# The first eight experts of a PEER block mixed by DVE in SBUF, with another order of the row buffers

## The diff under test

Buffers are taken in another order from the eighth expert on. The values of the first eight experts of the first block are scaled and summed by DVE into `early_sum` in SBUF, with no diagonal matrix and no matmul for them; the sum is added to the first tile's rows ahead of PE's sum. PE's first mixing waits until DVE's eight are done. DVE begins the second block's search before the first dot, with 15 steps placed by hand. The wait for the whole output projection stands ahead of the twelfth gather, no longer ahead of the eighth.

```diff
--- before.py
+++ after.py
@@ -35,7 +35,24 @@
 NBUF = 10
 OUT_ORDER = ((0, 0), (0, 1), (1, 0), (2, 0), (3, 0), (1, 1), (2, 1), (3, 1))
 OUT_BANK = (4, 5, 6, 7, 4, 5, 6, 7)
-DOTS_AT = {3: 2, 4: 3, 5: 2}
+ON_DVE = 8
+FIRST_RING = 7
+RING_ORDER = (0, 1, 2, 3, 7, 8, 9, 4, 5, 6)
+
+
+def row_buffer(m):
+
+    return m if m < FIRST_RING else RING_ORDER[(m - FIRST_RING) % NBUF]
+
+
+def last_in_buffer(m):
+
+    return max((j for j in range(max(0, m - NBUF), m) if row_buffer(j) == row_buffer(m)), default=None)
+
+
+def times_used(m):
+
+    return sum(row_buffer(j) == row_buffer(m) for j in range(m + 1))
 
 
 def outs_until(i, e):
@@ -165,6 +182,7 @@
         keys = part(192, [2 * HEADS, P])
         uv = [part(kb, [2, D]) for kb in (80, 88, 144, 152, 96, 104, 64, 72, 112, 120)]
         diag = part(168, [NDIAG, P])
+        early_sum = part(172, [D])
         x1T = part(176, [KD, P])
         qs = part(180, [2 * 256])
         qTs = part(182, [4, P])
@@ -326,6 +344,7 @@
         coef_ready = sem("coef_ready")
         diag_ready = sem("diag_ready")
         v_mixed = sem("v_mixed")
+        early_added = sem("early_added")
         values_added = sem("values_added")
         ln2_loaded = sem("ln2_loaded")
         ln2_var = sem("ln2_var")
@@ -462,11 +481,11 @@
 
 
             def gather(n, k):
-                b, use = (K * n + k) % NBUF, (K * n + k) // NBUF
+                b, before = row_buffer(K * n + k), last_in_buffer(K * n + k)
                 if k == 0:
                     pool.wait_ge(experts_found, n + 1)
-                if use:
-                    pool.wait_ge(v_mixed, K * n + k - NBUF + 1)
+                if before is not None:
+                    pool.wait_ge(v_mixed, before + 1)
                 pool.indirect_dma_start(uv[b].rearrange("p a d -> p (a d)"), None, peer_uv,
                                         bass.IndirectOffsetOnAxis(idxU[n % 2][:, k:k + 1], 0)
                                         ).then_inc(uv_gathered[b], 16)
@@ -478,7 +497,7 @@
                         pool.wait_ge(out_projected, outs_until(NT - 1, 0))
                     if n == 0 and k == 6:
                         pool.wait_ge(out_projected, outs_until(1, 1))
-                    if n == 0 and k == 7:
+                    if n == 0 and k == 11:
                         pool.wait_ge(out_projected, 2 * NT)
                     gather(n, k)
 
@@ -653,6 +672,8 @@
                 act.activation(ga16[:, one], acts[n % 2][:, one], ACT.Gelu_apprx_tanh).then_inc(acts_gelu, 1)
                 act.wait_ge(acts_gelu, m + 1)
                 act.activation(coef[:, one], ga16[:, one], ACT.Copy, scale=gates[n % 2][:, one]).then_inc(coef_ready, 1)
+                if m < ON_DVE:
+                    return
                 act.wait_ge(coef_ready, m + 1)
                 if m >= NDIAG:
                     act.wait_ge(v_mixed, m - NDIAG + 1)
@@ -966,11 +987,16 @@
                     pe.wait_ge(x_added, 2 * NT)
                 if head == 0 and k == 0 and tile >= 2:
                     pe.wait_ge(values_added, tile - 1)
-                pe.wait_ge(diag_ready, m + 1)
+                if m < ON_DVE:
+                    return
+                if m == ON_DVE:
+                    pe.wait_ge(v_mixed, ON_DVE)
+                pe.wait_ge(diag_ready, m + 1 - ON_DVE)
                 for e in range(2):
                     last = pe.matmul(PS[:, 4 + 2 * (tile % 2) + e], diag[:, m % NDIAG],
-                                     uv[m % NBUF][:, 1, 512 * e:512 * e + 512],
-                                     start=head == 0 and k == 0, stop=head == HEADS - 1 and k == K - 1)
+                                     uv[row_buffer(m)][:, 1, 512 * e:512 * e + 512],
+                                     start=head == 0 and k == (0 if tile else ON_DVE),
+                                     stop=head == HEADS - 1 and k == K - 1)
                 last.then_inc(v_mixed, 1)
 
             def step(n):
@@ -1420,21 +1446,36 @@
             def gate_values(n):
                 dve.wait_ge(exps_ready, n + 1)
                 if n >= 2:
-                    dve.wait_ge(diag_ready, K * (n - 1))
+                    dve.wait_ge(diag_ready, K * (n - 1) - ON_DVE)
                 link(dve.reciprocal(erec[:, :], esum[:, :]))
                 linked()
                 link(dve.tensor_scalar(gates[n % 2][:, :], ex, erec[:, 0:1], None, ALU.mult))
 
             def dot(n, k):
                 m = K * n + k
-                dve.wait_ge(uv_gathered[m % NBUF], 16 * (m // NBUF + 1))
-                dve.tensor_tensor_reduce(uv[m % NBUF][:, 0], uv[m % NBUF][:, 0], x1[:, n // HEADS], 1.0, 0.0,
+                b = row_buffer(m)
+                dve.wait_ge(uv_gathered[b], 16 * times_used(m))
+                dve.tensor_tensor_reduce(uv[b][:, 0], uv[b][:, 0], x1[:, n // HEADS], 1.0, 0.0,
                                          ALU.mult, ALU.add, acts[n % 2][:, k:k + 1]).then_inc(u_dotted, 1)
 
+            def mix_early(k):
+                dve.wait_ge(coef_ready, k + 1)
+                v = uv[row_buffer(k)][:, 1]
+                if k == 0:
+                    dve.tensor_scalar(early_sum, v, coef[:, 0:1], None, ALU.mult).then_inc(v_mixed, 1)
+                else:
+                    dve.wait_ge(v_mixed, k)
+                    dve.scalar_tensor_tensor(early_sum, v, coef[:, k:k + 1], early_sum, ALU.mult, ALU.add
+                                             ).then_inc(v_mixed, 1)
+
             def add_values(tile):
 
+                if tile == 0:
+                    dve.scalar_tensor_tensor(x1[:, 0], x1[:, 0], ALPHA, early_sum, ALU.mult, ALU.add
+                                             ).then_inc(early_added, 1)
+                    dve.wait_ge(early_added, 1)
                 dve.wait_ge(v_mixed, K * HEADS * (tile + 1))
-                dve.scalar_tensor_tensor(x1[:, tile], x1[:, tile], ALPHA,
+                dve.scalar_tensor_tensor(x1[:, tile], x1[:, tile], ALPHA if tile else 1.0,
                                          PS[:, 4 + 2 * (tile % 2):6 + 2 * (tile % 2)].rearrange("p a b -> p (a b)"),
                                          ALU.mult, ALU.add).then_inc(values_added, 1)
 
@@ -1463,15 +1504,44 @@
                 pass
             gate_values(0)
             dve.wait_ge(x1_ready, 2)
-            ahead, dotted = retrieval(1), 0
-            for s in range(2, 2 * NT):
-                mixed(s)
-                for _ in range(DOTS_AT.get(s, 0)):
-                    dot(0, dotted)
+            ahead = retrieval(1)
+
+            def search(steps):
+                for _ in range(steps):
                     next(ahead, None)
-                    next(ahead, None)
-                    dotted += 1
-            step(0, dotted, ahead)
+
+            mixed(2)
+            search(4)
+            mixed(3)
+            search(4)
+            dot(0, 0)
+            search(1)
+            mixed(4)
+            dot(0, 1)
+            search(1)
+            mix_early(0)
+            dot(0, 2)
+            search(1)
+            mix_early(1)
+            dot(0, 3)
+            search(1)
+            mixed(5)
+            mix_early(2)
+            dot(0, 4)
+            search(1)
+            mix_early(3)
+            dot(0, 5)
+            search(1)
+            mix_early(4)
+            mixed(6)
+            dot(0, 6)
+            search(1)
+            mix_early(5)
+            dot(0, 7)
+            mix_early(6)
+            mixed(7)
+            mix_early(7)
+            step(0, ON_DVE, ahead)
             for n in range(1, BLOCKS):
                 dve.wait_ge(x1_ready, 2 * (n // HEADS) + 2)
                 step(n)
```

## What the kernel has to compute

```python
x = layer_norm(DEEPNORM_ALPHA * x + mix, ln1_g[l], ln1_b[l])      # mix = merged @ w_o[l]
ffn = peer_layer(x, peer_w_q[l], peer_sub_keys[l], peer_u[l], peer_v[l])
x = layer_norm(DEEPNORM_ALPHA * x + ffn, ln2_g[l], ln2_b[l])

def block(xb):                                   # 128 tokens, in peer_layer
    ...                                          # 8 heads; for each the top 16 of 128 x 128 experts: e, gates
    u = peer_u[e]
    act = jax.nn.gelu(jnp.einsum('thkd,td->thk', u, xb).astype(jnp.float32))
    return jnp.einsum('thk,thkd->td', (gates * act).astype(xb.dtype), peer_v[e])
```

## Baseline

| | |
|---|---|
| median of 3 runs | 1775.29 us (1772.72 to 1775.65) |
| the profiled execution | 1778.49 us, its span 1776.7 us |
| PE, DVE, ACT, POOL busy | 87%, 67%, 41%, 39% of the span |
| gathers of expert rows | 541.10 MB in 512 indirect DMAs, 74.1% of the 16 DMA engines' span |
| median from the issue of a gather to its landing | 19.9 us |
| chain that ended last | DMA 42% (gathers 40%), PE 36%, DVE 13%, ACT 5% |

### One profiled run, no edit

How to read it: one execution, slowest core, us unless ns; L and a number is a source line. 1 busy time by engine, 2 the same in 40 slices (tenths; PEclk the granted TensorE clock), 3 DMA queues, 4 the chain that set the end, 5 groups by cost and what they waited for, 6 DMA issues and landing times.

```text
span 1776.7 us, 15381 instructions
## 1 busy us (share of the span) xinstructions
PE 1546.7 (87%) x4664; PEld 773.1 (44%) x4664; DVE 1195.6 (67%) x2617; ACT 725.9 (41%) x1880; POOL 698.7 (39%) x600
## 2 busy tenths in 40 slices
PE   6989899899999897988888888889888888979876
PEld 4886778676443332333333333324333333424222
DVE  7699647352668766677666666766766676666664
ACT  1322445220145544444444444544444444444443
POOL 4545422100254444443444444444444444444441
PEclk9999989999999999999999999999999999999999
DMA  6623412064599999999999999999999999999994
GB/s 190 125 60 63 131 36 95 13 226 201 206 418 421 421 421 421 422 421 421 421 421 422 421 422 421 421 422 421 421 422 421 414 421 421 405 422 420 418 422 203
DMA packets 126948, 591.25 MB, mean 333 GB/s; under 512 B 14848, under 2 KB 51840, under 8 KB 60160
## 3 DMA queue, kind: packets, MB, share of 16 engines
q0 software_dynamic: 75088, 541.10, 74.1%
q1 hardware_dynamic: 49952, 48.05, 8.8%
q10 hardware_dynamic: 1824, 1.11, 0.3%
HBM read 584.85 MB, written 4.19 MB: 332 GB/s over the span
## 4 chain that ended last, share of the span: by engine, by line
DMA 42%; PE 36%; DVE 13%; ACT 5%; issue 3%; POOL 1%; SPq 0%; DVEq 0%; POOLq 0%
DMA arena<-in_peer_uv,idxU 40%; PE PS L971 16%; DVE arena L1033 6%; PE PS L717 5%; PE PS L941 4%; DVE arena L1431 4%; PE PS L916 3%; DMA w_in_s<-in_w_in 2%; PE PS L904 2%; PE PS L847 1%; ACT arena L659 1%; POOL arena L470 1%; PE PS L827 1%; PE PS L808 1%; ACT arena L655 1%
## 5 line engine op out<-in xcount | busy, mean ns | idle before, releaser
L971 PE MATMUL PS<-arena 128*128 128x512 f32 x2048 | 992.8, 621 | 181.8 <-ACT arena L659 179.5
L470 POOL DMA_INDIRECT arena<-in_peer_uv,idxU x512 | 567.2, 1108 | 851.8 <-PE PS L971 674.9
L1431 DVE CUSTOM_DVE_ANT_0 arena<-arena 128x1024 f32<-128x1024 f32 x512 | 626.2, 1224 | 404.0 <-DMA arena<-in_peer_uv,idxU 404.0
L971 PEld LDWEIGHTS PS<-arena 128*128 128x128 f32 x2048 | 371.8, 194 | 768.4 <-ACT arena L659 421.4
L653 ACT ACTIVATE arena<-acts 128x1 f32<-128x1 f32 x512 | 103.5, 202 | 646.1 <-DVE acts L1431 645.2
L1033 DVE TENSOR_TENSOR arena<-arena 128x512 f32<-128x512 f32 (+12 forms) x227 | 208.9, 934 | 52.4 <-ACT arena L591 32.4
L659 ACT ACTIVATE arena<-sq,arena 128x128 f32<-128x128 f32 x512 | 205.4, 401 | 17.2
L655 ACT ACTIVATE arena<-arena,gates 128x1 f32<-128x1 f32 x512 | 150.9, 295 | 17.0
L422 POOL TENSOR_TENSOR w_lo<-w_in_s,w_hi 128x1024 fp32r<-128x1024 f32 x33 | 85.0, 2580 | 120.7 <-ACT w_hi L545 120.7
L717 PE MATMUL PS<-x_hi,w_lo 128*128 128x512 f32 x256 | 105.8, 413 | 17.6 <-DVE x_lo L1033 10.4
L941 PE MATMUL PS<-arena 128*128 128x512 f32 x256 | 119.9, 592 | 0.4 <-DMA arena<-in_w_pq 0.4
(11 more groups left out here) (181 smaller groups left out, 1116.8 us busy)
## 6 DMA issues: line engine op xcount, KB each, us to landing
w_in_s<-in_w_in SPq DMA_DIRECT2D x36, 512.0 KB, 3.9
arena<-in_w_pq SPq DMA_DIRECT2D x8, 1024.0 KB, 16.7
arena<-in_peer_uv,idxU POOLq DMA_INDIRECT x512, 19.9
arena<-in_w_o SPq DMA_DIRECT2D x2, 2048.0 KB, 15.4
arena<-in_xT SPq DMA_DIRECT2D x4, 512.0 KB, 8.9
arena<-in_w_pa SPq DMA_DIRECT2D x1, 2048.0 KB, 8.4
arena<-in_w_pb SPq DMA_DIRECT2D x1, 2048.0 KB, 8.1
arena<-in_x SPq DMA_DIRECT2D x4, 512.0 KB, 5.2
```

Of the source, the lines that this page charges most:

```text
L470: pool.indirect_dma_start(uv[b].rearrange("p a d -> p (a d)"), None, peer_uv, bass.IndirectOffsetOnAxis(idxU[n % 2][:, k:k + 1], 0)).then_ ...
L971: last = pe.matmul(PS[:, 4 + 2 * (tile % 2) + e], diag[:, m % NDIAG], uv[m % NBUF][:, 1, 512 * e:512 * e + 512], start=head == 0 and k == ...
L1431: dve.tensor_tensor_reduce(uv[m % NBUF][:, 0], uv[m % NBUF][:, 0], x1[:, n // HEADS], 1.0, 0.0, ALU.mult, ALU.add, acts[n % 2][:, k:k + 1] ...
```

## On the chip

Change in run time: -0.38%.

The changed kernel takes 1768.49 us (median of 8 runs, 1765.17 to 1769.2), the kernel before 1775.07 us beside it (8 runs, 1772.72 to 1776.69). The ratio is 0.9962, its 95% interval 0.9951 to 0.9972: faster by 6.6 us. The profiled executions have spans of 1776.7 and 1766.8 us, 9.9 us apart; that of the kernel before took 1778.49 us, 3.4 us more than its median.

The account below looks back on a forecast made before the run. Expert-row transfers were taken to bound the kernel from about 500 us: 1775.3 - 9.9 (idle transfer time filled) + 1 (small gaps) = 1766.4 us, range 1763.5 to 1771.5.

Parts of the forecast that it names:

- The bound: From about 500 us expert-row transfers, at 420 GB/s, bound the kernel; only their idle time before that can be won.
- The hole: Between seventh and eighth gathers, 468.15 to 481.88 us: 4.2 MB of transfer missing, 9.9 us to be won.
- The dates: DVE's first four mixes about 467, 470, 474, 477 us; query copy near 489; eighth mix ends near 495.5.
- the last term: PE's first mix ends near 499.5 us, transfers busy until about 503, then 1.7 us an expert; small gaps cost 1 us.
- The rival: DVE's serial first-block chain delays PE's first mix to 517 us; transfers idle 14 us, time about 1779 us; slower 0.05.

## Review

### Why the prediction was right in its mechanism, and short in one term

The main cause of the measured outcome: the transfers of expert rows set the time from about 455 us on, and they no longer stand still while PE ends the output projection. From 470 to 485 us they moved 161 GB/s before and 423 after. From 460 to 520 us they moved 352 GB/s before and 401 after; against 421 GB/s the kernel before lacked 9.8 us of transfer and the changed one 2.9 us, 7.0 us less; the kernel became faster by 6.6 us in the median. The two profiled executions are 9.9 us apart, but 1.75 us of that lie ahead of the first gather and 1.2 us behind 520 us, where the kernel before moved 418 GB/s and the changed one 420 (1300 to 1720 us), and no run shows that these belong to the change.

- The bound: the forecast said that only idle time of the transfers ahead of 500 us could be won. This held. Both kernels run at 421 GB/s between 520 and 1300 us.
- The hole: it was forecast at 9.9 us, to be filled by gathers eight to eleven, which go into buffers that DVE has released. This held, and both halves are needed. With DVE's mixing but the old order of the buffers the kernel took 1775.07 us, the same as the 1775.68 us beside it: gathers wait in one queue, and the eighth still stood 12.55 us for a buffer that the output projection used. With the new order but the mixing on PE it took 1783.6 us, 7.9 us more than the kernel before, since the eighth gather then waits for PE's first mix. The early search was in both of these, so without the other two it wins nothing; whether the two would win as much without it no run shows.
- The dates: DVE's first four mixes were put at 467, 470, 474 and 477 us and began at 463.5, 466.5, 470.1 and 473.0; the query copy was put near 489 and began at 486.8; the eighth mix was put at 495.5 and ended at 493.2. All are early by 2 to 4 us, of which 1.75 us is the earlier first gather. That the first gather came earlier was not forecast. It was issued at 452.98 to 454.22 us in the seven traces of kernels with changed code, and at 455.00 us in the one trace of the kernel before; whether it belongs to the change no run here shows.
- The step that failed is the last term, the handover from DVE to PE: PE's first mix was to end near 499.5 us, the transfers were to be busy until about 503 us, PE was to catch up at 1.7 us an expert, and 1 us was charged for small gaps. The gaps took 2.9 us: 360 GB/s from 500 to 520 us is (421 - 360) x 20 / 421 = 2.9 us. The date of 499.5 us came true by luck, as two misses cancelled: DVE's eighth mix ended 2.3 us earlier than forecast, and from there to PE's release it took 6.3 us instead of 4. The date of 503 us and the pace of 1.7 us failed. The transfers ran dry at about 500.5 us and not at 503 (33 GB/s from 500.5 to 501 us), as the first gather came 1.75 us earlier, the eighteen gathers issued by then are 45 us of transfer at 2.5 us each, and hardly a gap stood ahead of them. And PE was slow: it did nothing from 488.1 to 495.5 us, and the granted clock stood at 0.50 of 2.4 GHz from 490 to 500 us. The first mix took 4 us until its buffer was free (499.5) instead of 1.7 us, and the next gathers came 2.3 and 2.0 us later.
- Lateness or clock: with eight extra products for PE to do in that wait, the clock stayed at 1.00. PE's first mix was as late (42.3 us after the first gather in both), yet the nineteenth gather came 1.8 us sooner after the eighteenth, and the stretch from 500 to 520 us ran at 421 GB/s. So in the trace the slow clock is what makes the gap. That kernel took 1768.71 us, though, ratio 0.9953 with an interval of 0.994 to 0.9966, which overlaps the changed kernel's 0.9951 to 0.9972: in time the clock's share is not shown.
- What the gap costs in time: with ACT's query copy moved behind the eighth expert, PE mixed from 488.1 us and the stretch from 500 to 520 us ran at 420 GB/s. Timed side by side with the changed kernel, the medians were 1766.91 against 1769.76 us, 2.85 us, which agrees with the 2.9 us of transfer between 396 and 415 GB/s over 455 to 520 us. An earlier timing of the same two kernels had 1767.7 against 1768.49 us, 0.8 us only. So filling the gap wins time, and how much is known roughly.
- The rival, that DVE's serial chain would push the end of PE's first mix to 517 us, did not come: it ended near 499.5 us. The chain was long because of one stop, 9.4 us for the sixth coefficient.

The Trainium skill, "TensorE: Matmul & The Clock Gate", section "Loop structure matters more than you think", says that a long wait for a DMA between matmuls lets TensorE's clock fall to its lower level, so that the matmul behind it runs cold. The trace here agrees, with a wait for another engine in place of a DMA: a granted clock of 0.50 behind the wait, and up to 1192 ns for a matmul instruction against a median of 592 ns.

### What to carry to other kernels

Where a ring of buffers feeds one queue of transfers, list for each issue what it waits for: moving work to free buffers earlier and reordering the buffers were worth nothing (1775.07 us) and a loss (1783.6 us) alone, and 6.6 us together. A gap behind the one that was filled can take part of the win back (here 2.9 us): at each handover from one engine to another compare when the transfers in flight run out with when the next buffer comes free, and look for small copies that stand in an engine's order ahead of what is now urgent (moving one such copy won 2.85 us beside the changed kernel, 0.8 us in an earlier timing). PE came back from this handover at half its clock, after 7.4 us without work, and the first releases were then the slow ones.

### What the runs showed of the hardware

- An indirect gather's issue on GpSimd took 0.93 to 0.97 us when DVE was idle and 1.45 to 1.98 us for several of those issued while DVE ran back to back. The Trainium skill, "SBUF — State Buffer", section "Who interferes with whom", says that a DVE instruction with two SBUF inputs contends with a GpSimd instruction that reads SBUF; DVE's mixes and dots have two, and the trace agrees in part: the issue at 467.67 us took only 0.93 us beside a dot. It cost no transfer here: with the query copy later, issues of up to 1.99 us stood beside 423 GB/s.
- The clock outlasted the wait: PE was busy again from 495.52 us, and the granted clock was still 0.50 in the stretch from 498 to 500 us, 0.93 from 500 to 502 us and 1.00 after it.
